# Routing in a deeper pipeline with another order on each engine, and expert scatters that skip their padding rows

## The edit

In the routing phase the steps of a tile are spread over one round more (22 rounds in place of 21), and the order within a round is another on every engine. PE starts each round with the projection and has the transposes near its end. GpSimd adds the shift (h2) ahead of the cast DMA. The bias correction is split, its two halves apart in PE's and VectorE's rounds. Buffers are one deeper: x1t 7 for 6, h2f 3 for 2, h2r with its scatter counts 5 for 4. In the expert phase the accumulating scatter gets a bound, so that rows with a token number over 2047 are not written.

```diff
@@ phase_route
-xt_in ...; x1_out = [... for i in range(6)]; rows_out = [... for i in range(4)]
+xt_in ...; x1_out = [... for i in range(7)]; rows_out = [... for i in range(5)]
...
@@ pe(e)
-                for t in range(NT + 5):
-                    n = t - 1
-                    if 0 <= n < NT:
-                        b = n % 2
-                        e.wait_ge(*G.at("h2", n))
-                        ... # transposes of h2f[b], then the projection of t
+                for t in range(NT + 6):
                     if t < NT:
                         for nb in range(2):
...
                             m.then_inc(*P.tick("m", t, nb))
-                    n = t - 2
+                    n = t - 5
+                    if 0 <= n < NT:
+                        e.wait_ge(*V.at("gT", n))
+                        if n >= 1:
+                            e.wait_ge(*V.at("corr", n - 1, 1))
+                        e.matmul(pbtF[1], lhsT=gT[n % 2], rhs=bdn[:, 0:512], start=True, stop=True).then_inc(*P.tick("bd", n, 0))
+                    n = t - 3
...
                         m.then_inc(*P.tick("lg", n))
-                    n = t - 3
+                    n = t - 4
...
                         e.transpose(pbtF[0][0:NE, 0:128], gall[n % 2], ident_f).then_inc(*P.tick("gT", n))
-                    n = t - 4
-                    ... # both halves of bd, each after VectorE's corr of the one before
+                    n = t - 2
+                    if 0 <= n < NT:
+                        e.wait_ge(*G.at("h2", n))
+                        ... # transposes of h2f[n % 3]
+                    n = t - 5
+                    if 0 <= n < NT:
+                        e.wait_ge(*V.at("corr", n, 0))
+                        e.matmul(pbtF[1], lhsT=gT[n % 2], rhs=bdn[:, 512:1024], start=True, stop=True).then_inc(*P.tick("bd", n, 1))
@@ act(e): order of a round
-h2b(t-1), h2T(t-1), ss/ln/rs2(t), e4(t-2)
+ss/ln/rs2(t), e4(t-3), h2T(t-2), h2b(t-1)
@@ dve(e): order of a round
-h2a(t-1), m/x1(t), h2T(t-1), corr 0 and 1(t-4), rank to dest(t-3), lg to gall(t-2)
+h2a(t-1), m/x1(t), corr 0(t-5), lg to gall(t-3), rank to dest(t-4), h2T(t-2), corr 1(t-5)
@@ pool(e)
-                for t in range(NT + 5):
+                for t in range(NT + 6):
+                    n = t - 1
+                    if 0 <= n < NT:
+                        e.wait_ge(*V.at("h2a", n))
+                        e.tensor_tensor(out=h2f[n % 3], in0=h2f[n % 3], in1=sh2b, op=ALU.add).then_inc(*G.tick("h2", n))
                     if t < 10:
                         cast_weights(e, 54 + t)
-                    n = t - 1
-                    if 0 <= n < NT:
-                        b = n % 2
-                        e.wait_ge(*V.at("h2a", n))
-                        e.tensor_tensor(out=h2f[b], in0=h2f[b], in1=sh2b, op=ALU.add).then_inc(*G.tick("h2", n))
-                    n = t - 3
+                    n = t - 4
                     ... # the four scatters of tile n, from h2r[n % 5] in place of h2r[n % 4]
-                    n = t - 4
+                    n = t - 5
                     ... # x1b and the store of tile n, x1t[n % 7] in place of x1t[n % 6]
@@ phase_experts, pool(e)
+                last_token = e.to_reg(T - 1)
...
                         e.indirect_dma_start(out=out_d[:, :], out_offset=bass.IndirectOffsetOnAxis(ap=tok[(t - 1) % 6][:, 0:1], axis=0),
-                                             in_=yy[(t - 1) % 3], in_offset=None, compute_op=ALU.add).then_inc(*acc_out[(t - 1) % 3].tick(t - 1))
+                                             in_=yy[(t - 1) % 3], in_offset=None, bounds_check=last_token, oob_is_err=False,
+                                             compute_op=ALU.add).then_inc(*acc_out[(t - 1) % 3].tick(t - 1))
```

More of the change, by code:

```diff
@@ L1114, in phase_route @@
             P, A, V, G = engine_counts("route")
-            small_in = loaded("route_small"); modb_in = loaded("route_modb"); wout_in = loaded("wout"); xt_in = loaded("xres", 2); x1_out = [count("x1_out%d" % i, 16) for i in range(6)]
-            pad_out = count("pad_out", 16); rows_out = [count("rows_out%d" % i, 16) for i in range(4)]
+            small_in = loaded("route_small"); modb_in = loaded("route_modb"); wout_in = loaded("wout"); xt_in = loaded("xres", 2); x1_out = [count("x1_out%d" % i, 16) for i in range(7)]
+            pad_out = count("pad_out", 16); rows_out = [count("rows_out%d" % i, 16) for i in range(5)]
             AR.push()
             wout = AR.get(BF16, [8, D])
-            xt = [AR.get(F32, [D]), AR.get(F32, [D])]; x1t = [AR.get(F32, [D]) for _ in range(6)]
-            h2f = [AR.get(F32, [D]), AR.get(F32, [D])]; junk = AR.get(BF16, [D])
-            h2r = [AR.get(BF16, [XW]) for _ in range(4)]; h2T = [AR.get(F32, [8, 128]), AR.get(F32, [8, 128])]; wrf = AR.get(F32, [8, NE])
+            xt = [AR.get(F32, [D]), AR.get(F32, [D])]; x1t = [AR.get(F32, [D]) for _ in range(7)]
+            h2f = [AR.get(F32, [D]) for _ in range(3)]; junk = AR.get(BF16, [D])
+            h2r = [AR.get(BF16, [XW]) for _ in range(5)]; h2T = [AR.get(F32, [8, 128]), AR.get(F32, [8, 128])]; wrf = AR.get(F32, [8, NE])
             tails = [h[:, D:XW].bitcast(F32) for h in h2r]
@@ L1200, in pe @@
                         e.transpose(pbtF[0][0:NE, 0:128], gall[n % 2], ident_f).then_inc(*P.tick("gT", n))
-                    n = t - 4
+                    n = t - 2
                     if 0 <= n < NT:
[L1203 to L1210, removed]
+                        e.wait_ge(*G.at("h2", n))
+                        if n >= 1:
+                            e.wait_ge(*A.at("h2T", n - 1))
+                            e.wait_ge(*V.at("h2T", n - 1))
+                        for c in range(8):
+                            m = e.transpose(pb[2 + c // 4][:, (c % 4) * 128:(c % 4 + 1) * 128],
+                                            h2f[n % 3][:, c * 128:(c + 1) * 128], ident_f)
+                            if c == 3:
+                                m.then_inc(*P.tick("h2Ta", n))
+                        m.then_inc(*P.tick("h2Tb", n))
+                    n = t - 5
+                    if 0 <= n < NT:
+                        e.wait_ge(*V.at("corr", n, 0))
+                        e.matmul(pbtF[1], lhsT=gT[n % 2], rhs=bdn[:, 512:1024], start=True, stop=True).then_inc(*P.tick("bd", n, 1))
                 e.wait_ge(*V.at("asum", NT - 1))
@@ L1217, in act @@
             def act(e):
-                for t in range(NT + 2):
-                    n = t - 1
-                    if 0 <= n < NT:
-                        b = n % 2
[L1222 to L1230, removed]
+                for t in range(NT + 4):
                     if t < NT:
@@ L1234, in act @@
                             e.wait_ge(*A.at("rs2", t - 1))
-                        e.activation(out=junk, in_=x1t[t % 6], func=AF.Square, accum_out=ss[:, t:t + 1]).then_inc(*A.tick("ss", t))
+                        e.activation(out=junk, in_=x1t[t % 7], func=AF.Square, accum_out=ss[:, t:t + 1]).then_inc(*A.tick("ss", t))
                         e.wait_ge(*A.at("ss", t))
@@ L1246, in act @@
                                      accum_out=se).then_inc(*A.tick("e4", n))
+                    n = t - 2
+                    if 0 <= n < NT:
+                        b = n % 2
+                        e.wait_ge(*P.at("h2Ta", n))
+                        if n >= 2:
+                            e.wait_ge(*P.at("lg", n - 2))
+                        e.activation(out=h2T[b][:, 0:4, :], in_=pb[2][:, :].rearrange("p (a b) -> p a b", a=4),
+                                     func=AF.Copy).then_inc(*A.tick("h2T", n))
+                    n = t - 1
+                    if 0 <= n < NT:
+                        e.wait_ge(*G.at("h2", n))
+                        if n >= 5:
+                            e.wait_ge(*rows_out[n % 5].at(n - 5))
+                        e.activation(out=h2r[n % 5][:, 0:D], in_=h2f[n % 3], func=AF.Copy).then_inc(*A.tick("h2b", n))
             def dve(e):
@@ L1252, in dve @@
                 e.memset(a_sum[:, 0, :], 0.0)
-                for i in range(4):
+                for i in range(5):
                     e.memset(tails[i], 0.0)
@@ L1259, in dve @@
                 e.tensor_scalar(out=padtail[:, 0:1].bitcast(I32), in0=pcol[:, 1:2], scalar1=float(T), scalar2=None, op0=ALU.add).then_inc(*V.tick("padrow"))
-                for t in range(NT + 5):
+                for t in range(NT + 6):
                     n = t - 1
                     if 0 <= n < NT:
-                        b = n % 2
                         e.wait_ge(*A.at("rs2", n))
[L1265 to L1269, removed]
+                        if n >= 3:
+                            e.wait_ge(*P.at("h2Tb", n - 3))
+                            e.wait_ge(*A.at("h2b", n - 3))
+                        e.scalar_tensor_tensor(out=h2f[n % 3], in0=x1t[n % 7], scalar=rs2[:, n:n + 1], in1=gs2b, op0=ALU.mult,
                                                op1=ALU.mult).then_inc(*V.tick("h2a", n))
@@ L1274, in dve @@
```

(95 more changed lines are left out.)

## What the kernel has to compute

```python
x = x + g1 * mixed                                  # mixed = (...) @ w_out
h2 = rms_norm(x, norm2_g) * (1.0 + sc2) + sh2
x = x + g2 * moe_ffn(h2, ...)

# moe_ffn: N = 16384 tokens, 32 experts, top 4
logits = xt @ w_router + b_router
top_val, top_idx = lax.top_k(logits, 4)
gates = jax.nn.softmax(top_val, axis=-1)
... # rows sorted by expert, each expert padded to whole blocks
x_rows = x_pad[row_tok]
hc = xb @ w_up[e] + b_up[e]
g = jnp.minimum(hc[:, :1024], 7.0)
lin = jnp.clip(hc[:, 1024:], -7.0, 7.0)
y = ((lin + 1.0) * g * jax.nn.sigmoid(1.702 * g)) @ w_down[e] + b_down[e]
y = jax.ops.segment_sum(y_rows * row_gate[:, None], row_tok, num_segments=N + 1)[:N]
```

## The kernel as it stood

| what | value |
|---|---|
| three timed runs | 3693.25, 3795.45, 3991.77 us |
| the profiled execution's own time | 3709.71 us |
| span of its slowest core | 3708.1 us |
| spans of the eight cores | 3608.7 to 3708.1 us |
| busy, share of the span | PE 80%, VectorE 43%, ScalarE 35%, GpSimd 35% |
| DMA of the core | 550.91 MB, mean 149 GB/s |
| software queue q0 | 490.30 MB, its packets 65.6% of the 16 engines' span |
| L1517, the accumulating scatter | x95, 1632 ns each, 636.5 us idle ahead of it, 472.9 of them until DMA out<-arena |

### Its profile

How to read it: one execution, slowest core, us unless ns; L and a number is a source line. 1 busy time by engine, 2 the same in 40 slices (tenths; PEclk the granted TensorE clock), 3 DMA queues, 4 the chain that set the end, 5 groups by cost and what they waited for, 6 DMA issues and landing times.

```text
span 3708.1 us, 59660 instructions; the slowest of 8 cores (3608.7 to 3708.1 us)
## 1 busy us (share of the span) xinstructions
PE 2968.5 (80%) x19887; PEld 1629.4 (44%) x19887; DVE 1584.7 (43%) x3068; ACT 1281.8 (35%) x2343; POOL 1289.1 (35%) x1355
## 2 busy tenths in 40 slices
PE   6547899999999998599343434797978889999987
PEld 6435565666665663244122211343433434444433
DVE  1336666666666661032133333332433334444433
ACT  0634676676666764221011110121212112222211
POOL 0015655655555551100024343132422333333322
PEclk9878999999999995599666665898989999999998
DMA  4767856657647549973677224999999975886897
GB/s 146 225 165 101 114 87 104 92 99 103 103 77 114 84 82 113 142 118 80 111 143 164 94 84 143 279 217 236 234 217 232 213 137 129 202 195 150 201 217 196
DMA packets 161815, 550.91 MB, mean 149 GB/s; under 512 B 74704, under 2 KB 108112, under 8 KB 148272
## 3 DMA queue, kind: packets, MB, share of 16 engines
q0 software_dynamic: 127408, 490.30, 65.6%
q1 hardware_dynamic: 29728, 44.22, 3.9%
q10 hardware_dynamic: 4384, 12.58, 1.1%
HBM read 1198.94 MB, written 221.00 MB: 383 GB/s over the span
## 4 chain that ended last, share of the span: by engine, by line
PE 56%; DMA 24%; issue 6%; POOL 5%; DVE 4%; ACT 3%; SPq 1%; another core or an unknown queue 0%; POOLq 0%; DVEq 0%; ACTq 0%
DMA out<-arena 13%; PE py L570 6%; PE pg L1561 5%; PE pbt L576 5%; PE pl L1572 5%; PE py L1546 5%; PE pl L562 4%; PE pg L540 4%; DMA arena<-wupb_scr,widx_sb 4%; PE pg L537 3%; DMA arena<-w_down,widx_sb 2%; PE pg L1175 2%; DMA arena<-x_seq 2%; PE py L1072 2%; PE pg L1076 2%
## 5 line engine op out<-in xcount | busy, mean ns | idle before, releaser
L682 ACT ACTIVATE arena<-pg 128x512 bf16<-128x512 f32 (+3 forms) x640 | 361.2, 565 | 270.0 <-PE pg L540 249.3
L1592 ACT ACTIVATE arena<-pbt 128x1024 bf16<-128x1024 bf16 x95 | 97.3, 1024 | 843.2 <-PE pbt L1536 836.2
L1517 POOL DMA_INDIRECT out<-arena x95 | 155.0, 1632 | 636.5 <-DMA out<-arena 472.9
L1561 PE MATMUL pg<-arena 128*128 128x512 bf16 x1520 | 372.0, 401 | 0.0
L1546 PE MATMUL py<-arena 128*128 128x512 bf16 x1520 | 346.2, 381 | 25.4 <-DMA arena<-w_down,widx_sb 21.7
L1572 PE MATMUL pl<-arena 128*128 128x512 bf16 x1520 | 344.6, 380 | 0.0
L570 PE MATMUL py<-arena 128*128 128x128 bf16 x5120 | 315.6, 220 | 7.4 <-DVE arena L824 3.2
L570 PEld LDWEIGHTS py<-arena 128*128 128x128 bf16 x5120 | 290.9, 98 | 38.5 <-issue 37.1
L562 PE MATMUL pl<-arena 128*128 128x129 bf16 x2368 | 258.5, 233 | 25.9 <-ACT arena L682 15.1
L1631 DVE TENSOR_SCALAR arena<-pg 128x1024 f32<-128x1024 f32 x95 | 116.4, 1225 | 359.5 <-PE pg L1561 357.4
L537 PE MATMUL pg<-arena 128*128 128x512 bf16 (+3 forms) x640 | 252.9, 395 | 0.1
(11 more groups left out here) (275 smaller groups left out, 5129.7 us busy)
## 6 DMA issues: line engine op xcount, KB each, us to landing
wupb_scr<-w_up POOLq DMA_DIRECT2D x64, 2048.0 KB
arena<-x_seq SPq DMA_DIRECT2D x32, 512.0 KB, 5.2
arena<-ada_w POOLq DMA_DIRECT2D x16, 1024.0 KB, 7.4
arena<-w_in POOLq DMA_DIRECT2D x40, 256.0 KB, 12.2
arena<-x_seq ACTq DMA_DIRECT2D x16, 512.0 KB, 4.6
y_scr<-arena SPq DMA_DIRECT2D x64, 128.0 KB, 8.1
arena<-y_scr SPq DMA_DIRECT2D x8, 1024.0 KB, 8.6
out<-arena POOLq DMA_DIRECT2D x16, 512.0 KB, 3.0
```

Source lines behind the costliest of these rows:

```text
L682: e.activation(out=pT[(t + 1) % 4][:, 0:nq], in_=bS[(t + 1) % 2][:, 0:nq], func=AF.Exp, scale=SCALE).then_inc(*A.tick("exp", t + 1))
L1517: e.indirect_dma_start(out=out_d[:, :], out_offset=bass.IndirectOffsetOnAxis(ap=tok[(t - 1) % 6][:, 0:1], axis=0), in_=yy[(t - 1) % 3], in ...
L1561: m = e.matmul(pg[:, nb * 512:(nb + 1) * 512], lhsT=xT[:, k, :], rhs=wu(t, k, nb * 512), start=False, stop=(k == 7))
```

## A guess before measuring

Routing was taken as bound by PE or VectorE, with a DMA floor during casts; experts by PE only in the middle stretch. Routing's 80 us and experts' 55 make 135 to 145 off some 3700: 3560 us, range 3460 to 3665.

## On the chip

The edit saved 3.4% of the run time.

The changed kernel is faster: the ratio of its time to that of the kernel before is 0.9662, 95% interval 0.9602 to 0.9722, some 125 us off 3700. Its times were 3578.89 and 3579.43 us, those of the kernel before 3692.31 to 3709.71 us. The median over all five runs of the changed kernel is 3682.47 us, because in three of them the cores of one die or of both had a lower granted clock and longer spans, as in some executions of every kernel here; such runs aren't compared.

What follows compares the result with a forecast made beforehand.

Steps and rivals of the forecast that it cites:

- A ring through all the engines set the old rounds: Routing: no engine is full; a ring of waits through GpSimd, VectorE and PE sets the 26.3 us between tiles.
- The fullest engine, about 13.5 us a round: Routing after the casts: with the ring cut, PE or VectorE with its small waits sets about 13.5 us a round.
- Ten rounds at 20 us: Routing while casts run: DMA engines set a floor of 19.7 us of transfer a tile, so ten rounds at 20 us.
- the routing term: Routing: 80 us less, up to 145 if the casts hold nothing up.
- 422 and 340 us: Routing: some 422 us now; ten rounds at 20 us, seven at 13.5 and five draining at 9, together 340 us.
- 55 us: Experts: gain from unwritten padding rows, some 50 us early and 10 to 20 late, part hidden, taken as 55 us.
- some 50 of engine time: Early experts: a fifth of each scatter is padding, 1 us a unit over some 50 units, some 50 us.
- the forecast's 10 to 20: Late experts: every third unit is padding alone, so leaving it out saves 10 to 20 us.
- The way to no gain: Scatters behind casts keep first rounds near 26 us, weight loads fill experts' DMA: about 3665 us; within 2% 0.10.

## Looking back

### Why the prediction was right, and where it missed

**The main cause.** The time fell by the routing phase. With the new routing alone the kernel took 0.9723 of the time before (interval 0.9653 to 0.9794), about 103 us; with the bound on the expert scatters alone 0.9898 (0.9815 to 0.9981), about 38 us; both together 0.9662 (0.9602 to 0.9722), about 125 us. The forecast was faster, 135 to 145 us off, 3560 us; the kernel took 3579 us. Direction and causes held, three of the sizes did not.

**A ring through all the engines set the old rounds: right.** The prediction said that GpSimd's shift-add of a tile waited behind scatters that needed the results of the same round, while PE's projection stood behind the transposes of that tile. The chain of waits of the kernel before shows it; the shift-add (L1415) ahead of it starts at 2090.78 us, the next at 2117.09 us:

```profile
2093.47 1.94 PE pl L1165 x8
2095.41 4.48 PE pg L1175 x16
...
2101.75 1.06 PE pbt L1210 x2
...
2109.60 0.97 POOL xg_scr L1422
...
2113.58 2.35 POOL arena L1427
```

After the shift-add come PE's transposes (L1165), the projection (L1175) and the bias correction (L1210), then VectorE's small steps, GpSimd's scatters (L1422) and its residual sum (L1427). No transfer is in it, and taking all casts out of the old routing left its rounds at 26.3 us. With casts ahead of the phase the old order took 467.3 us and the new one 297.1 us (medians of the cores), with the same work on each engine. Most of that, 133 us, was there even when PE still did its transposes first (334.7 us), of the tile two rounds back in place of one; the place of the transposes gave the other 38 us. How the 133 us divide between the distance of one more round and the new orders on the other engines was not tried.

**"The fullest engine, about 13.5 us a round": a little low.** The rounds after the casts were 14.4 to 14.8 us with PE and VectorE busy some 70% of the time each, and some 14 of VectorE's 65.80 busy us were small casts held up beside GpSimd's additions (up to 2.6 us in place of 0.18), and such a cast is part of the ring too. What was left is not a full engine but a shorter ring: VectorE's second half of the correction lets PE go on with the first half of the next (L1170), the logits (L1181) stand behind it, and VectorE's top four need them.

**"Ten rounds at 20 us" while casts run: the step that missed most.** It priced a round's transfers as the DMA engines' busy share times the round, 0.75 of 26.3 us. With casts the new rounds were 26.6 us, no shorter than the old, at a busy share of 0.96. Casts alone move 110 GB/s with the engines full, so one takes 19 us, and a tile's own transfers 5 us more (0.19 of 26.3 us in the old rounds without casts): an estimate of 24 us, where the share of the new rounds gives 25.5 (0.96 of 26.6). The share in the old rounds could not be scaled to a full engine. Whether full engines alone set the 26.6 us stays open: with the stores of the residual issued by SyncE, out of the queue of the casts, routing was 364 to 368 us on three cores but up to 398.5 on the others (396 to 409 in the changed kernel), and those stores landed in 14 to 25 us in place of 20 to 38. In the trace after, VectorE waited 76.1 us for stores of the residual and 50.0 us for loads of x, and for neither before. With casts the new order was worth 95 us, without them 170: 75 us of its gain went to the transfers. That the routing term still came out near its 80 us (95 by the phase) is luck: both sides of the difference were too short. From the first projection to the experts' first gather the prediction had 422 and 340 us; the medians of the cores were 471.2 and 378.8. Part of it is the start, which the sum left out. There the old kernel had 42 us between its first two projections, as the second stood behind transposes that waited for the small loads, and the new one 18.

**"55 us" from the padding rows: probably too high.** The bound alone gave 38 us by time (7 to 68 by its interval) and 42 us by the experts' median; put on top of the new routing it took the time from 3611.6 to 3579.2 us (medians), 32 us. From the first to the 51st unit the median core took 743.3 us before and 716.8 with the bound alone, 26 us less where the forecast had some 50 of engine time; from there to the last unit's start 580.6 and 565.1, 15 us less, inside the forecast's 10 to 20. On core 1 the early stalls come in bursts. The longest step between two units in each burst was 28.4, 29.6, 27.2 and 29.5 us before, 25.2, 21.6, 24.5 and 24.0 with the bound alone, but 30.4, 27.9, 25.1 and 30.1 in the changed kernel, so the bound shortened these steps in one kernel and not in the other. Between bursts a unit takes PE's 12.6 us in all three, and skipped rows give nothing. What else fills those long steps, a new expert's weights by the look of the chain, was not tried.

**The way to no gain** was named as scatters stuck behind casts near 26 us a round and experts filled by weights. Its first half came true in the stretch with casts, but cost only part of the gain, as the first rounds ran ahead before the buffers were used up (four steps of 7 to 18 us) and ten came after the casts.

### What to carry to other kernels

When a loop over several engines has no full engine, look for the place where an engine needs something that another made in the same round, and put a round between the two; then look again, since the next ring or the transfers behind it will set the new period. Before a faster stage is priced, measure what its background transfers take with the engines full, not their busy share beside idle engines. Rows that need not be written can be left out of a scatter by a bound, but here that paid only where the DMA engines, not PE, set the pace. And when a reordering puts two engines' work side by side, look whether a small instruction on one of them has become long.

### What the runs showed of the hardware

- An indirect DMA with a bound kept its packets: with 3968 rows out of bounds the trace has the same 161815 packets, 3968 more of them under 512 B, and 16.22 MB less.
- A cast DMA from HBM to HBM (f32 to bf16) wrote 110 GB/s with all 16 DMA engines busy 0.98 of the time, on eight cores at once; the expert stretch, at a share of 0.91, moved 220 GB/s. So with one kind of transfer busy engines moved half of what they moved with another.
- The same logits matmuls on PE (L1181, 128x32 f32) took 1.9 us for 16 in some rounds and 3.55 us in others of the changed kernel, with a mean granted clock of 0.63 in that stretch, between its levels of 1.2 and 2.4 GHz. Denser routing did not lift the clock: it was 0.61 to 0.64 before.
- VectorE's cast of 128x32 elements (f32 to bf16, L1314) took 0.18 us in ten tiles of the changed kernel and 2.3 to 2.6 us in six, in all six and in none of the ten while GpSimd added 128x1024 f32 (2.35 us). With PE's transposes at the head and the casts ahead of routing it took 0.18 us in all 16.
- Stores of 512 KB beside queued casts landed in 20 to 38 us from GpSimd's queue, behind the casts, and in 14 to 25 us from SyncE's queue.
